# The sums of the MLP weight quarters taken from GpSimd to VectorE

### What does this kernel compute?

```python
D_MODEL, D_FF, DEPTH = 1024, 4096, 2
def channel_mlp(x, shift, scale, gate, p):
    h = rms_norm(x, p['norm2']) * (1 + scale) + shift
    z = jax.nn.relu(h @ p['mlp_w1'])          # (640, 1024) @ (1024, 4096)
    return x + gate * ((z * z) @ p['mlp_w2']) # (640, 4096) @ (4096, 1024)
```

### What does the change do?

GpSimd makes no sums any more. VectorE makes the same four sums of each unit, as two pairs placed in its own program among the splits and the takes. For the first seven-product unit of a layer the pairs stand beside the takes of the first plain unit. For the others they stand in the w1 unit two before: in the first of these (`p0 + 2`) after `take_11` and after `take_12`, in the second (`p0 + 4`) after the splits that follow `take_u` and after `take_11`, and in the remaining eleven of a layer before `take_u` and before `take_22`. The waits on `w_lo_ready` and `plain_done` that GpSimd had are gone, since VectorE itself makes the splits; the wait for the load stays, and now VectorE performs it.

```diff
--- before.py
+++ after.py
@@ -878,23 +878,6 @@
                             pool.wait_ge(max_ready, signals(pair_at[(l, "A", b - 2, 1)]))
                         build_table(do, pool, b, table_ready)
 
-            def sum_quarters(n):
-
-
-                if units[n][2:] == (1, 0):
-                    pool.wait_ge(plain_done, 2 * PLAIN * units[n][0] + 1)
-                    last = None
-                else:
-                    last = max(m for m in range(n) if units[m][1] == "w1")
-                pool.wait_ge(w_dma[n % 2], dma_count(n))
-                q = {i: w_sum[:, i - 1, :].rearrange("p (k c) -> p k c", k=4) for i in range(1, 5)}
-                for i in range(1, 5):
-                    one, two = {1: (quarter(n, "21"), quarter(n, "22")), 2: (q[1], quarter(n, "11")),
-                                3: (quarter(n, "11"), quarter(n, "21")), 4: (q[2], quarter(n, "12"))}[i]
-                    if last is not None:
-                        pool.wait_ge(w_lo_ready, splits(last, W1_ORDER.index(f"s{i}")))
-                    do(pool.tensor_tensor(q[i], one, two, ALU.add), sums_ready)
-
             for l in range(DEPTH):
                 normalise(l, "C")
 
@@ -911,9 +894,6 @@
                 pool.wait_ge(m_done, acc_ix.at[(l, "pool", 1)] + 1)
                 window_sums(do, pool, l, 0, pool_t0, pool_t1, pool_rc0)
                 normalise(l, "AD")
-                for n in range(45 * l + MLP0 + PLAIN, 45 * l + MLP0 + MLP_UNITS):
-                    if units[n][1] == "w1":
-                        sum_quarters(n)
 
 
         @block.scalar
@@ -1350,6 +1330,16 @@
                     dve.wait_ge(w_hi_ready, splits(n, b))
                     do(V.tensor_tensor(ring_block(w_lo, n, b), block_source(n, b), f32(ring_block(w_hi, n, b)), ALU.subtract),
                        w_lo_ready)
+
+            def sum_quarters(n, which):
+
+
+                dve.wait_ge(w_dma[n % 2], dma_count(n))
+                q = {i: w_sum[:, i - 1, :].rearrange("p (k c) -> p k c", k=4) for i in range(1, 5)}
+                for i in which:
+                    one, two = {1: (quarter(n, "21"), quarter(n, "22")), 2: (q[1], quarter(n, "11")),
+                                3: (quarter(n, "11"), quarter(n, "21")), 4: (q[2], quarter(n, "12"))}[i]
+                    do(V.tensor_tensor(q[i], one, two, ALU.add), sums_ready)
 
             def ada_tick(first, k):
 
@@ -1793,8 +1783,10 @@
                 p0 = U + MLP0
                 dve.wait_ge(m_act, acc_ix.last_reader(acc_ix.at[(l, "rstd2")])[1])
                 take_plain(p0, 0)
+                sum_quarters(p0 + 2, (1, 2))
                 take_plain(p0, 1)
                 low_z(p0, 0, 1)
+                sum_quarters(p0 + 2, (3, 4))
                 low_z(p0, 1, 2)
                 split_lo_blocks(p0 + 2, (0, 1))
                 take_plain(p0 + 1, 0)
@@ -1811,16 +1803,28 @@
                         if n > p0 + 2:
                             add_y(n - 1, 3)
                         split_lo_blocks(nxt, (0,))
+                        if seven and n > p0 + 4:
+                            sum_quarters(nxt + 1, (1, 2))
                         take_u(n)
                         split_lo_blocks(nxt, (1, 2))
+                        if n == p0 + 4:
+                            sum_quarters(nxt + 1, (1, 2))
+                        elif seven and n > p0 + 4:
+                            sum_quarters(nxt + 1, (3, 4))
                         take_22(n)
                         split_lo_blocks(nxt, (3,))
                         take_11(n)
-                        if seven and n > p0 + 2:
+                        if n == p0 + 4:
+                            sum_quarters(nxt + 1, (3, 4))
+                        if n == p0 + 2:
+                            sum_quarters(nxt + 1, (1, 2))
+                        elif seven:
                             split_lo_blocks(nxt + 1, (0, 1))
                         take_21(n)
                         take_12(n)
-                        if seven and n > p0 + 2:
+                        if n == p0 + 2:
+                            sum_quarters(nxt + 1, (3, 4))
+                        elif seven:
                             split_lo_blocks(nxt + 1, (2,))
                     elif units[n - 1][1] == "w1":
                         low_z(n - 1, 1, 1)
```

### Where does the old version spend its time?

One profiled execution on the slowest core, in us unless ns is written; L12 is line 12 of the kernel. 1 busy time (PEld: TensorE's weight loads), 2 busy tenths in 40 slices (PEclk: granted clock), 3 DMA queues, 4 the chain that ended last, 5 costly groups with the idle time before them and its releaser, 6 DMA issues.

```text
span 1684.7 us, 29622 instructions
## 1 busy us (share of the span) xinstructions
PE 1566.3 (93%) x11426; PEld 1448.7 (86%) x11426; DVE 1096.0 (65%) x1825; ACT 843.8 (50%) x1477; POOL 301.0 (18%) x211
## 2 busy tenths in 40 slices
PE   6878997899999999999988889978999999999998
PEld 4755895589999999999976579946999999999998
DVE  4554346858677777777565434487677777777763
ACT  4555533766545454544355454257666545454442
POOL 0003003520212212121000130054011221212100
PEclk9989997999999999999998799979999999999999
DMA  9630453312222223222735206351212222222221
GB/s 321 212 98 1 74 147 115 106 37 64 76 76 76 76 76 98 65 90 76 241 110 162 66 1 126 99 163 55 73 54 74 77 76 75 90 77 86 76 76 63
DMA packets 150867, 160.23 MB, mean 95 GB/s; under 512 B 16390, under 2 KB 132808, under 8 KB 150728
## 3 DMA queue, kind: packets, MB, share of 16 engines
q1 hardware_dynamic: 150024, 158.13, 30.9%
q10 hardware_dynamic: 576, 0.16, 0.0%
q0 software_dynamic: 128, 0.05, 0.0%
HBM read 153.41 MB, written 4.65 MB: 94 GB/s over the span
## 4 chain that ended last, share of the span: by engine, by line
PE 74%; DVE 12%; ACT 8%; issue 3%; SPq 1%; DMA 1%; ACTq 0%; DVEq 0%
PE ps L1907 32%; PE ps L2280 20%; PE ps L2044 11%; PE ps L2296 3%; PE ps L2068 2%; DVE extrema L1571 1%; ACT pt_c L925 1%; PE ps L1942 1%; PE ps L1886 1%; DVE extrema L1554 1%; PE ps L2121 1%; SPq L728 1%; PE ps L2016 1%; PE ps L2099 1%; PE ps L1916 1%
## 5 line engine op out<-in xcount | busy, mean ns | idle before, releaser
L925 ACT ACTIVATE w_hi<-w_raw 128x512 fp32r<-128x512 f32 (+1 forms) x242 | 189.0, 781 | 199.4 <-PE ps L1907 93.7
L2280 PE MATMUL ps<-x_hi,w_hi 128*128 128x322 f32 x784 | 244.5, 312 | 0.0
L2280 PE MATMUL ps<-x_lo,w_hi 128*128 128x322 f32 x784 | 244.1, 311 | 0.0
L2280 PE MATMUL ps<-x_hi,w_lo 128*128 128x322 f32 x784 | 243.3, 310 | 0.0
L1907 PE MATMUL ps<-z_hi,w_hi 128*128 128x384 f32 (+1 forms) x1024 | 234.4, 310 | 0.3 <-DVE xT L1613 0.3
L1907 PE MATMUL ps<-z_lo,w_hi 128*128 128x384 f32 (+1 forms) x1024 | 233.1, 309 | 0.0
L1907 PE MATMUL ps<-z_hi,w_lo 128*128 128x384 f32 (+1 forms) x1024 | 233.1, 309 | 0.0
L896 POOL TENSOR_TENSOR w_sum<-w_raw 128x512 f32<-128x512 f32 x56 | 79.3, 1416 | 682.6 <-DMA w_raw<-in_mlp_w 517.2
L1351 DVE TENSOR_TENSOR w_lo<-w_raw,w_hi 128x512 fp32r<-128x512 f32 x212 | 192.3, 907 | 7.3
L1907 PEld LDWEIGHTS ps<-z_hi,w_hi 128*128 128x128 f32 x1024 | 157.1, 188 | 2.0 <-DVE xT L1613 2.0
L1907 PEld LDWEIGHTS ps<-z_hi,w_lo 128*128 128x128 f32 x1024 | 156.2, 188 | 0.0
(11 more groups left out here) (299 smaller groups left out, 3065.6 us busy)
## 6 DMA issues: line engine op xcount, KB each, us to landing
w_raw<-in_mlp_w SPq DMA_DIRECT2D x64, 1024.0 KB, 5.3
ada_own<-in_w_ada SPq DMA_DIRECT2D x54, 512.0 KB, 4.3
w_raw<-in_w_in SPq DMA_DIRECT2D x14, 1024.0 KB, 8.6
ada_mix<-in_w_ada SPq DMA_DIRECT2D x21, 512.0 KB, 7.5
ada_room<-in_w_ada SPq DMA_DIRECT2D x15, 512.0 KB, 8.8
w_raw<-in_w_out SPq DMA_DIRECT2D x8, 768.0 KB, 5.3
ada_first<-in_w_ada SPq DMA_DIRECT2D x6, 512.0 KB, 9.1
x_in<-in_x_sample SPq DMA_DIRECT2D x1, 2048.0 KB, 8.9
```

The source lines that it names most:

```text
L925: do(nc.scalar.activation(out, in_, ACT.Copy), sem)
L2280: last = M.matmul(bank(b, XW), w[r][:, k, :], x_of(x, x_name)[:, k, :], start=k == 0 and q == 0 and not more, stop=k == 3 and q == 2, skip ...
```

### How fast was the old version?

| what | value |
|---|---|
| time, median of 3 runs | 1682.64 us (1682.15 to 1686.71) |
| the profiled execution's time, and its span | 1686.71 us, 1684.7 us |
| PE busy | 1566.3 us (93%) |
| DVE (VectorE) busy | 1096.0 us (65%) |
| ACT (ScalarE) busy | 843.8 us (50%) |
| POOL (GpSimd) busy | 301.0 us (18%) |
| the sums on POOL (L896) | 112 instructions, 56 of each form |
| the chain that ended last | PE 74%, DVE 12%, ACT 8% of the span |

### What did the forecast say?

The prediction took TensorE to bound the MLP, with a loop of load and VectorE adding 1.1 us in each of 22 units, 24 us, about 2 us on top and about 2 us off; it forecast 1704 us, 1687 to 1716 us.

### Did it help?

Change in run time: +1.5%.

The kernel after took 1708.67 us (median of 4 runs, 1704.37 to 1712.07) against 1682.56 us for the kernel before (median of 4 runs, 1682.15 to 1686.71): a ratio of 1.0148, 95% interval 1.0119 to 1.0177, so slower by 20 to 30 us. The profiled execution took 1708.6 us, its span was 1706.8 us. The prediction was 1704 us.

What follows compares the result with a forecast made beforehand.

Steps and rivals of the forecast that it cites:

- TensorE bounds the MLP and VectorE can only make it wait: MLP, 540 to 580 us: TensorE busy for all 40 us, VectorE for 30.2 us; the change can hardly gain there.
- By its share of busy time the extra work fits into VectorE: VectorE in the MLP: four sums add 2.8 us a unit, contention's end returns some 1.7 us; by busy share that fits.
- A sum costs 0.69 us on VectorE: Each sum on VectorE was taken to cost the 0.69 us of one block's split alone; four add 2.8 us a unit.
- The end of the contention with GpSimd: VectorE in each unit: gives back some 1.7 us, 1.0 in the pair at 531.21 us, 0.5 and 0.25 later.
- `take_22` starts 1.9 us later, outruns a slack of 0.9 us, and 0.75 us is won back up to the last split: Eleven w1 units a layer: waiting for the load delays take_22 to about 536.1 us; last split and next load come 1.1 us later.
- The loop is 1.1 us longer than TensorE's period: MLP units: load and VectorE form a loop 1.1 us longer than TensorE's in each of 22 units, 24 us.
- the stretch where the loop sets in and runs out: Where the loop sets in, about 2 us come on top of the 24 us.
- the gain before VectorE takes the first plain unit's products out of their banks: Ahead of the first plain takes GpSimd no longer slows VectorE: about 2 us go off.
- The counter-case: Load issued a microsecond earlier: VectorE keeps ahead of TensorE, only contention goes, about 1680 us; faster was given 0.08.
- The strongest rival: Follow-up's rival: 1.45 us of sums before take_22 alone hold TensorE; moving them gives 1680 to 1686 us; no chance stated.

### Why was the prediction right?

The prediction put the kernel at 1704 us, in 1687 to 1716 us, and it took 1708.67 us. The main cause of the loss is the wait for the weight load, which the change brought into VectorE's program ahead of two operations that free TensorE's banks (`take_u`, and `take_22`, which takes product 22). It closes a loop: VectorE's last split of a unit lets the next load start, the load lands 5.24 us later, VectorE waits 2.27 us for it, and all that follows in VectorE and ScalarE up to the next last split hangs on it. The loop takes 27.69 us where TensorE needed 26.63 us for the same w1 and w2 unit in the kernel before. With the same sums placed where the load has already landed, the kernel took 1685.68 us beside 1685.04 us for the kernel before; with the sums in place but reading a resident table, so that no load is waited for (the sums of weights are then left out), 1680.78 us.

- TensorE bounds the MLP and VectorE can only make it wait: right. Before, TensorE was busy for all of a 40 us window; after, for 39.17 us, at the same granted clock.
- By its share of busy time the extra work fits into VectorE: right. VectorE was busy for 30.2 of 40 us before and 31.2 us after; with both pairs of sums placed later it was busy for 32.2 us, and the time was that of the kernel before.
- A sum costs 0.69 us on VectorE: right, 0.691 to 0.695 us in all 112. The end of the contention with GpSimd was put at 1.7 us a unit, and was a little more: the sums add 112 x 0.693 = 77.6 us, VectorE's busy time rose by 23.3 us, so 54.3 us came off VectorE's other work, 1.9 us for each of the 28 units if shared out evenly. The mean split of a 512-column block from the raw weights fell from 907 to 692 ns. The Trainium skill, SBUF — State Buffer, section "Who interferes with whom", says that a VectorE instruction with two inputs in SBUF contends with a GpSimd instruction that reads SBUF. The trace agrees: a pair of splits took 2.39 us beside GpSimd's sums and 1.42 us without them.
- `take_22` starts 1.9 us later, outruns a slack of 0.9 us, and 0.75 us is won back up to the last split: right. Counted from the load's issue it began after 10.21 us instead of 8.45 us, 1.8 us later. In the kernel before it had ended at 534.74 us, and the first weight load of the product that needs its bank began at 535.61 us, a slack of 0.87 us. From its start to the next load passed 17.36 us instead of 18.10 us, 0.74 us won back. TensorE's matmuls waited for it 23 times, 0.92 us each.
- The loop is 1.1 us longer than TensorE's period: right, 1.06 us over nine periods of the first layer and 1.15 us over nine of the second.
- The term that was mis-sized is the stretch where the loop sets in and runs out. The prediction took 22 periods at 1.1 us, 24 us, and 2 us on top, 26 us in all; the traces have 19.9 us in eighteen steady periods and 8.1 us in the units around them, 28.0 us together. With four more periods at 1.1 us taken out of the 8.1 us, 3.7 us are left where 2 us had been put.
- The other mis-sized term was the gain before VectorE takes the first plain unit's products out of their banks, put at 2 us in all. It was 3.4 us, 1.7 us in each layer: four subtractions that took 3.63 us beside GpSimd's sums take 2.08 us. These two misses, 2.0 us and 1.4 us, pull against each other: the terms came to 24.6 us where 24 us had been forecast, and that closeness is in part luck.
- The sum was not carried through. Its own terms, 24 us and 2 us on and 2 us off, make 24 us, and on 1682.6 us that is 1706.6 us; the forecast of 1704 us lies 2.6 us below, for no stated reason. The medians lie 26.1 us apart, so the time by its own sum would have been the nearer one.
- The counter-case that the prediction named was that a load issued a microsecond earlier would keep VectorE ahead. The runs do not test that very shift, but they bear out what it rests on: where the load is no longer waited for, nothing is lost.

The strongest rival, that 1.45 us of sums right before `take_22` hold TensorE as such, falls too. With that second pair alone moved behind `take_11` (the next of VectorE's takes), the wait of the matmuls at `take_22` was gone and the kernel still took 1706.12 us, with a period of 27.68 us; TensorE then waited for the addition of the w2 result instead.

What stays open is small: why the units ahead of and behind the steady periods lost more in the second layer (5.2 us, against 2.9 us in the first), and the 2.5 us by which the rest of the span was shorter, which lies within what runs of one kernel differ by (1704.37 to 1712.07 us).

### What carries over to other kernels?

When work moves to another engine, its waits move with it: an engine that had nothing else to do can wait for a transfer for free (before, GpSimd waited 517 us for loads in 25 waits, and TensorE was busy for all of the 40 us window), but in an engine that runs its list in order that wait delays everything behind it (after, VectorE waited 2.27 us, and behind that nothing stood between its instructions up to `take_22`). If the engine's own work also releases the next transfer, look for the loop and add it up, transfer time included; it can be longer than the bounding engine's period while the engine's busy share is 78%. The Trainium skill, GPSIMD Engine Reference, section "Engine selection", prefers VectorE for elementwise operations and puts GpSimd at about half its speed with two inputs. The trace agrees on the price: the first sum took 1.26 us on GpSimd, with VectorE idle beside it, against 0.69 us on VectorE. Though each sum became cheaper, the kernel became 1.5% slower: the place and its wait decided and not the price.

### What had not been expected

With the second pair of sums moved behind `take_11`, out of the way of the stalled `take_22`, the period stayed at 27.68 us, as expected; where TensorE's stall would go was not foreseen. It had been expected at `take_u`, and it came at the addition of the w2 result, at up to 0.7 us each time. In a loop the place of the stall says little about its cause; the chain of waits, which held the load in every period of the kernel after, said it at once.
